# Eight-core hybrid decoder layer: keys and probabilities transposed by TensorE instead of by DMA, retention's squares added and epsilon supplied by VectorE, and the first loads of x asked for together

**Profile.** One profiled execution on the slowest core, in us unless ns is written; L12 is line 12 of the kernel. 1 busy time (PEld: TensorE's weight loads), 2 busy tenths in 40 slices (PEclk: granted clock), 3 DMA queues, 4 the chain that ended last, 5 costly groups with the idle time before them and its releaser, 6 DMA issues.

```text
span 1727.5 us, 24573 instructions; the slowest of 8 cores (1718.8 to 1727.5 us)
## 1 busy us (share of the span) xinstructions
PE 1675.4 (97%) x8162; PEld 796.8 (46%) x8162; DVE 932.0 (54%) x1516; ACT 662.8 (38%) x1048; POOL 314.3 (18%) x341
## 2 busy tenths in 40 slices
PE   5999999999997999999999999999999999999997
PEld 3544444554443544444544444444444444444444
DVE  4547645323568765566667533588743233233257
ACT  5531110221245676657677533244430111111144
POOL 0110001111003544434445444200000000000000
PEclk9999999999999999999999999999999999999998
DMA  7931255566362362223211645842241220420014
GB/s 162 200 51 42 64 126 135 89 97 117 109 197 64 76 114 57 59 51 69 50 38 19 165 136 145 218 105 46 38 68 26 48 37 7 67 37 13 7 49 147
DMA packets 85689, 144.53 MB, mean 84 GB/s; under 512 B 30656, under 2 KB 53184, under 8 KB 80832
## 3 DMA queue, kind: packets, MB, share of 16 engines
q0 software_dynamic: 25344, 62.40, 22.5%
q1 hardware_dynamic: 60224, 80.56, 15.4%
HBM read 165.74 MB, written 33.55 MB: 115 GB/s over the span
## 4 chain that ended last, share of the span: by engine, by line
PE 87%; DMA 5%; DVE 3%; ACT 2%; issue 2%; POOL 0%; DVEq 0%; SPq 0%; ACTq 0%; POOLq 0%
PE bank L1100 35%; PE bank L1140 32%; PE bank L1149 17%; PE bank L1312 2%; DMA W<-f_w 2%; DMA X<-x 1%; DMA WVS<-w_v 1%; DVE XC L1769 1%; DMA TW<-w_tail 1%; DVE X L1578 1%; DVE hT L1578 0%; PE bank L1250 0%; ACT SQN L1346 0%; PE bank L1253 0%; PE bank L1269 0%
## 5 line engine op out<-in xcount | busy, mean ns | idle before, releaser
L1140 PE MATMUL bank<-hT,W 128*128 128x512 bf16 (+1 forms) x2912 | 621.1, 374 | 10.8 <-DMA W<-f_w 6.2
L1140 PEld LDWEIGHTS bank<-hT,W 128*128 128x128 bf16 x2912 | 286.7, 99 | 334.9 <-issue 12.9
L1587 DVE TENSOR_TENSOR HID<-bank,STMP 128x512 bf16<-128x512 f32 (+1 forms) x182 | 122.2, 673 | 397.8 <-PE bank L1140 344.3
L1366 ACT ACTIVATE STMP<-bank 128x512 f32<-128x512 f32 (+1 forms) x182 | 105.6, 583 | 547.3 <-PE bank L1140 545.8
L1149 PE MATMUL bank<-HID,W 128*128 128x512 bf16 (+1 forms) x1448 | 311.9, 374 | 0.4 <-DVE HID L1587 0.4
L1597 DVE SCALAR_TENSOR_TENSOR X<-bank,X 128x512 f32<-128x512 f32 (+1 forms) x264 | 173.2, 673 | 87.1 <-PE bank L1149 86.9
L1149 PEld LDWEIGHTS bank<-HID,W 128*128 128x128 bf16 x1448 | 142.2, 98 | 162.7 <-issue 0.9
L1346 ACT ACTIVATE SQN<-X 128x1024 bf16<-128x1024 f32 (+2 forms) x100 | 85.3, 882 | 136.9 <-DVE X L1597 53.0
L1100 PE MATMUL bank<-hT,RW 128*128 128x512 bf16 x512 | 120.1, 383 | 0.3 <-ACT RSN L1355 0.3
L1100 PE MATMUL bank<-hT,LW 128*128 128x512 bf16 x512 | 120.2, 380 | 0.2 <-DVE SG L1810 0.2
L1100 PE MATMUL bank<-hT,GW 128*128 128x512 bf16 x512 | 119.5, 379 | 0.0
(11 more groups left out here) (184 smaller groups left out, 1802.6 us busy)
## 6 DMA issues: line engine op xcount, KB each, us to landing
W<-f_w POOLq DMA_DIRECT2D x44, 512.0 KB, 6.9
W<-f_w POOLq DMA_DIRECT2D x44, 256.0 KB, 10.0
park<-X SPq DMA_DIRECT2D x8, 1024.0 KB, 4.5
gate_scr<-GU SPq DMA_DIRECT2D x64, 128.0 KB, 2.3
GIN<-gate_scr SPq DMA_DIRECT2D x8, 1024.0 KB, 6.6
X<-park SPq DMA_DIRECT2D x8, 1024.0 KB, 16.1
X<-x SPq DMA_DIRECT2D x7, 1024.0 KB, 10.6
out<-X SPq DMA_DIRECT2D x12, 512.0 KB, 3.3
```

The costliest lines, as they stand in the source:

```text
L1140: ins = e.matmul(b[:, 0:n], w[:, r, k, :], hT(tb, k, o, n), start=k == 0, stop=k == 7)
L1366: e.activation(t, banks[ring.of[("up",) + key + (0,)]][:, 0:n], AF.Silu).then_inc(SILU.sem, SILU.tick(*key))
L1587: e.tensor_tensor(hid(tb, m - FIRST[GRP[m]], o, n), banks[ring.of[("up",) + key + (1,)]][:, 0:n], stmp(key, n), ALU.mult).then_inc(HIDDEN. ...
```

**Old kernel.**

| | before |
|---|---|
| median time of three runs, us | 1728.17 |
| profiled execution: its own time, us | 1729.09 |
| its span in the profile (slowest core), us | 1727.5 |
| spans of the eight cores, us | 1718.8 to 1727.5 |
| granted TensorE clock, cores | 0.991 to 0.995 of full speed |
| TensorE busy (PE) | 1675.4 us, 97%, 8162 matmuls |
| VectorE busy (DVE) | 932.0 us, 54% |
| ScalarE busy (ACT) | 662.8 us, 38% |
| GpSimd busy (POOL) | 314.3 us, 18% |
| chain of waits that ended last | PE 87%, DMA 5%, DVE 3%, ACT 2%, issue 2% |

**Reference program.**

```python
def retention_chunkwise(q, k, v):        # rotary already applied, 4 heads, dk 128, dv 256
    ...
    scores = jnp.einsum('bnihd,bnjhd->bnhij', q, k) * decay[None, None]
    inner = jnp.einsum('bnhij,bnjhe->bnihe', scores, v)
    kv = jnp.einsum('bnjhd,bnjhe,hj->bnhde', k, v, k_decay)
    ...
    return (inner + cross).reshape(B, S, H, dv)

def head_groupnorm(y, g):
    mu = jnp.mean(y, axis=-1, keepdims=True)
    var = jnp.mean(jnp.square(y - mu), axis=-1, keepdims=True)
    yn = (y - mu) * lax.rsqrt(var + EPS)
    ...

def reference(x, mem, ...):              # x: 8 x 2048 x 1024, mem: 8 x 256 x 1024
    for l in range(DEPTH):               # DEPTH = 1
        x = x + 0.5 * swiglu(rmsnorm(x, ffn1_norm[l]), ffn1_w1[l], ffn1_w3[l], ffn1_w2[l])
        h = rmsnorm(x, mix_norm[l])
        u = h @ w_in[l]                  # q, k, v, retention gate, LRU input, LRU gate
        ...
        ret = retention_chunkwise(rotary(q, pos), rotary(k, pos), v)
        ret = head_groupnorm(ret, ret_gn[l])
        y_ret = (jax.nn.silu(g_ret) * ret) @ w_ret_o[l]
        xc = causal_depthwise_conv(x_lru, conv_w[l], conv_b[l])
        hl = rg_lru(xc, ...)
        y_lru = (hl * jax.nn.gelu(g_lru)) @ w_lru_o[l]
        gates = jax.nn.sigmoid(h @ w_branch_gate[l] + b_branch_gate[l])
        merged = gates[..., :D] * y_ret + gates[..., D:] * y_lru
        x = x + merged @ w_out[l]
        hq = rmsnorm(x, xattn_norm[l])
        ...
        sc = jnp.einsum('bshd,bmhd->bhsm', xq, xk) * (X_HD ** -0.5)   # 4 heads, 256 memory tokens
        p = jax.nn.softmax(sc, axis=-1)
        xo = jnp.einsum('bhsm,bmhd->bshd', p, xv).reshape(B, S, D)
        x = x + xo @ w_xo[l]
        x = x + 0.5 * swiglu(rmsnorm(x, ffn2_norm[l]), ffn2_w1[l], ffn2_w3[l], ffn2_w2[l])
    return rmsnorm(x, final_norm)
```

**Patch.** The key transposes (14 units, four 128x128 tiles each) become matmuls against an identity, and VectorE copies the bank to SBUF. The transposes of the probabilities (16 tiles of 128 positions, eight 128x128 tiles each) become matmuls too, in two banks a tile, and ScalarE copies each bank. For retention's sums, VectorE adds the two halves of the squares, one matmul a head instead of three sums them over the partitions, and VectorE adds epsilon, from a table, while it copies the bank to SBUF. The steps of the mixers are put in another order: at their start, in each unit, and in the last unit, which has its own function now. In cross-attention the products of the norm are placed differently among the score steps. At the start the first four loads of x are asked for together, and the fifth waits for the second weight tile instead of the third. The constants for epsilon are built in fewer steps.

```diff
     two, three = ("mix", 2, 0), ("mix", 3, 0)
     yield "banks", 6
-    yield "ropeld", 0, 0
     yield "rstd", two
     yield "lru", 0, 0
-    yield "vproj", 0, 0
     yield from close(three)
     yield "ones", three
     yield from products(two, 0, 4)
+    yield "rstd", three
+    yield "vproj", 0, 0
+    yield "ropeld", 0, 0
+    yield "lru", 0, 1
     yield from products(two, 4, 8)
+    yield "conv", 0
+    yield "glu", 0, 0
+    yield "xcb", 0
+    yield "glu", 0, 1
     yield "qk", 0, 0, 0
-    yield "lru", 0, 1
-    yield "rstd", three
-    yield "conv", 0
-    yield "xcb", 0
+    yield "rgate", 0, 0, 0
+    yield from products(three, 0, 4)
+    yield "vproj", 0, 1
+    yield "lg", 0, 0, 0
+    yield "lg", 0, 0, 1
     yield "qk", 0, 0, 1
-    yield "glu", 0, 0
-    yield from products(three, 0, 4)
-    yield "lg", 0, 0, 0
-    yield "qk", 0, 0, 2
-    yield "glu", 0, 1
-    yield "vproj", 0, 1
-    yield "lg", 0, 0, 1
     yield "gw", 0
     yield "gw", 1
+    yield "rgate", 0, 0, 1
+    yield "vproj", 1, 0
+    yield "lg", 0, 1, 0
     yield from products(three, 4, 8)
-    yield "lg", 0, 1, 0
+    yield "qk", 0, 0, 2
+    yield "rgate", 0, 0, 2
+    yield "rgate", 0, 0, 3
     yield "qk", 0, 0, 3
+    yield "xmul", 0
+    yield "lg", 0, 1, 1
     yield "ropeld", 0, 1
-    yield "lg", 0, 1, 1
-    yield "xmul", 0
+    yield "vproj", 1, 1
 
 
 def after_keys(pn, tn):
@@ -471,140 +477,168 @@
     p, tb = u // 8, u % 8 // 2
     ns = PIECES[u]
     if u:
...
+def last_unit():
+
+    u, ns = 15, PIECES[15]
+    yield "decay", u
+    yield "score", u, 0
+    yield "score", u, 1
+    yield "drive", u
+    yield "vproj", u, 0
+    yield "stcopy", u
+    yield "vproj", u, 1
     yield "retout", u - 1, 0
-    yield "dev", u - 1
-    if more:
-        yield "qk", pn, tn, 0
     for n in ns[:1]:
         yield from gate_piece(n, 0, 1)
-    yield "retout", u - 1, 1
-    if more:
-        yield "lru", u + 1, 0
-    yield "score", u, 0
-    if more:
-        yield "conv", u + 1
-        yield "lru", u + 1, 1
-        yield "xcb", u + 1
-    yield "decay", u
-    yield "drive", u
-    for n in ns[:1]:
         yield from gate_piece(n, 1, 2)
-    yield "vproj", u, 0
-    if more:
-        yield "qk", pn, tn, 1
-    yield "vproj", u, 1
-    yield "score", u, 1
-    yield "stcopy", u
-    for n in ns[:1]:
         yield from gate_piece(n, 2, 3)
-    if more:
-        yield "lg", u + 1, 0, 0
-    yield "lruout", u
-    if more:
-        yield "lg", u + 1, 0, 1
+    yield "dev", u - 1
+    yield "rout", u, 0
+    yield "rout", u, 1
     for n in ns[:1]:
         yield from gate_piece(n, 3, 4)
...
         yield "xprob", i // 4, i % 4
     if i == 14:
         yield "xprob", 3, 3
+    if i > 0:
+        yield "xtrans", (i - 1) // 4, (i - 1) % 4
 
...
+            if tb == 2 and oc in (1, 4):
+                yield "xtrans", 3, 2 + oc // 4
...
                     ins.then_inc(ROUT.sem, ROUT.tick(u, h))
+                elif op == "ktrans":
+                    u, = a
+                    p, d, tb, o = ret(u)
+                    if d == 7:
+                        continue
+                    b = bank(s, (KTOUT, u))
+                    P.wait_ge(CDVE, 1)
+                    P.wait_ge(QKOUT, p, tb, 3)
+                    for h in range(2):
+                        for j in range(2):
+                            i = h * 2 + j
+                            ins = e.matmul(b[:, i * 128:(i + 1) * 128], qk_tile(tb, 2 + h)[:, o + j * 128:o + (j + 1) * 128],
+                                           identb[:, :], start=True, stop=True)
+                    ins.then_inc(KTMM.sem, KTMM.tick(u))
                 elif op == "state":
                     u, = a
                     d = u % 8
                     if d == 7:
                         continue
-                    P.wait_ge(KT_IN[u % 2], u, 1)
+                    P.wait_ge(KTOUT, u)
                     if d:
                         P.wait_ge(STCOPY, u)
                     elif u:
@@ -1272,18 +1340,13 @@
                     ins.then_inc(STATE.sem, STATE.tick(u))
                 elif op == "rsum":
                     u, h = a
-                    hh = 2 * (u // 8) + h
-                    if h == 0:
-                        _, before = sums.take(u, (DEV, u, 0))
-                        for sig, *ev in before:
+                    if u:
+                        P.wait_ge(EPSIN, u - 1)
+                    else:
+                        for sig, *ev in sums_freed:
                             P.wait_ge(sig, *ev)
-                    b = banks[6]
-                    P.wait_ge(CDVE, "sel")
-                    P.wait_ge(SQUARED, u, h)
-                    so = b[:, h * 256:(h + 1) * 256]
-                    e.matmul(so, onesb[:, :], cut(SQ, h * 512, 256), start=True, stop=False, skip_group_check=True)
-                    e.matmul(so, onesb[:, :], cut(SQ, h * 512 + 256, 256), start=False, stop=False, skip_group_check=True)
-                    e.matmul(so, sel[:, hh * 128:(hh + 1) * 128], epsr[:, :], start=False, stop=True,
+                    P.wait_ge(SQADD, u, h)
...
+                elif op == "xtrans":
+                    tb, j = a
+                    P.wait_ge(XPROB, tb, j, 1)
+                    for hf in range(2):
+                        b = bank(s + (hf,), (PXOUT, tb, j, hf))
+                        for c in range(4):
+                            ins = e.matmul(b[:, c * 128:(c + 1) * 128], cut(PEX, (j * 8 + hf * 4 + c) * 128, 128),
+                                           identb[:, :], start=True, stop=True)
+                        ins.then_inc(XTRANS.sem, XTRANS.tick(tb, j, hf))
                 elif op == "xout":
                     tb, oc = a
                     b = bank(s, (XATT, tb, oc))
                     P.wait_ge(VP_IN, "vp")
-                    for j in range(4):
-                        P.wait_ge(PX_IN[j], tb)
+                    P.wait_ge(PXOUT, tb, 3, 1)
                     px = cut(PX, (tb % 2) * KC * TB, KC, TB)
                     mm(b[:, :], [(cut(VP, c * D + oc * 128, 128), px[:, c, :]) for c in range(KC)]).then_inc(
...
                 elif op == "dev":
                     u, = a
-                    if u:
-                        A.wait_ge(RETOUT, u - 1, 1)
-                    else:
-                        A.wait_ge(PROD, ("mix", 3, 0), 7)
-                    A.wait_ge(RSUM, u, 1)
-                    e.activation(RS[:, :], banks[6][:, :], AF.Ln, scale=1.0 / 256.0).then_inc(
+                    A.wait_ge(EPSIN, u)
+                    e.activation(RS[:, :], RS[:, :], AF.Ln, scale=1.0 / 256.0).then_inc(
                         DEV.sem, DEV.tick(u, 0))
                     A.wait_ge(DEV, u, 0)
...
+                elif op == "xtrans":
+                    tb, j = a
+                    if tb == 0:
+                        A.wait_ge(MERGED, 3, 7)
+                    elif tb > 1:
+                        A.wait_ge(XOUT, tb - 2, 7)
+                    px = cut(PX, (tb % 2) * KC * TB, KC, TB)
+                    for hf in range(2):
+                        A.wait_ge(XTRANS, tb, j, hf)
+                        e.activation(px[:, 4 * hf:4 * hf + 4, j * 128:(j + 1) * 128],
+                                     banks[ring.of[s + (hf,)]][:, :].rearrange("p (a b) -> p a b", a=4), AF.Copy).then_inc(
+                            PXOUT.sem, PXOUT.tick(tb, j, hf))
...
+                elif op == "rsum":
+                    u, h = a
+                    V.wait_ge(SQUARED, u, h)
+                    e.tensor_tensor(cut(SQ, h * 512, 256), cut(SQ, h * 512, 256), cut(SQ, h * 512 + 256, 256),
+                                    ALU.add).then_inc(SQADD.sem, SQADD.tick(u, h))
+                elif op == "epsin":
+                    u, = a
+                    if u == 0:
+                        V.wait_ge(CACT, 8)
+                    else:
+                        V.wait_ge(RETOUT, u - 1, 1)
+                    if u == 8:
+                        V.wait_ge(EPS_IN, "eps")
+                    V.wait_ge(RSUM, u, 1)
+                    e.tensor_tensor(RS[:, :], banks[6][:, :], EPT[:, :], ALU.add).then_inc(EPSIN.sem, EPSIN.tick(u))
+                elif op == "ktrans":
+                    u, = a
+                    if u % 8 == 7:
+                        continue
+                    if u >= 2 and (u - 2) % 8 < 7:
+                        V.wait_ge(STATE, u - 2)
+                    elif u == 0:
+                        V.wait_ge(SUMMED, ("mix", 3, 0))
+                    V.wait_ge(KTMM, u)
+                    e.tensor_copy(cut(KT, (u % 2) * 512, 512), banks[ring.of[s]][:, :]).then_inc(KTOUT.sem, KTOUT.tick(u))
...
                     x_load("a", 0, 0, 4, 0, 256)
                     x_load("b", 0, 4, 4, 0, 256)
                     e.dma_start(out=gcol[:, :], in_=gains_d).then_inc(GAINS_IN.sem, GAINS_IN.tick("gains"))
-                    S.wait_ge(X_IN["b"], "b")
                     x_load("q0", 0, 0, 8, 256, 256)
```

(206 more changed lines are left out.)

105 lines of the change are left out of this document (29 added, 76 removed).

**After the run.** About level: a run takes 0.43% more time than it did.

The changed kernel takes 1735.62 us, median of five runs, against 1728.17 us before: a ratio of 1.0043, 95% interval 1.0030 to 1.0057, so 7.5 us slower.

The account below looks back on a forecast made before the run. TensorE was taken to bound the kernel nearly everywhere the change acts. TensorE's work 3.5, new waits 2, mixers' start -6, last units -2, earlier x -2 gave about -5 us: 1723 us, between 1707 and 1738 us.

Parts of the forecast that it names:

- allowance for new waits in cross-attention: Cross-attention: copies added on VectorE and ScalarE, with VectorE already busy 34.09 of 40 us, cause new waits of 2 us.
- The 3.5 us for TensorE's own work: Mixers and cross-attention: 184 added transposes, about 10 us, against 64 removed matmuls, about 7 us; balance some 3.5 us more.
- the price of a matmul in a stage that TensorE fills: TensorE, start to start: 0.11 us for a 256-column matmul, 0.05 to 0.06 us for a 128-column one.
- Taking the DMAs away freed nothing: Mixers and cross-attention: TensorE does not wait for the DMA transposes, so removing them frees nothing by itself.
- Taking 64 matmuls out: TensorE's own work: the 64 matmuls taken out are worth about 7 us.
- the strongest way to the other side: Every unit and score step: VectorE's additional operations delay TensorE some 0.6 us, over 32 places 19 us less gains, 1737 us.
- the norm's sum waits longer: Mixers' start: the norm's sum comes one projection earlier and waits longer; counted within the 6 us back.
- the 6 us: Mixers' start: matmuls placed before the 7.15 us cast wait and a recovering clock, less the norm's longer wait, return 6 us.
- The one for the last units: Mixers' last units: the new order may return 2 us of their 3.3 us.
- The one for asking for x earlier at the program's start: Program's first 40 us: asking for x earlier fills some TensorE idle time, though x and weights share DMA engines; 2 us.

**Why the prediction was wrong.**

The prediction was 1723 us, 5 us faster than before, from the sum 3.5 + 2 - 6 - 2 - 2: more work on TensorE, an allowance for new waits in cross-attention, and gains at the mixers' start, in their last units and at the program's start. Measured were 1735.62 us, 7.5 us slower (ratio 1.0043, interval 1.0030 to 1.0057).

**The main cause.** Two parts of the change cost 13.3 us together, the transposes of the probabilities on TensorE and the add of the squares on VectorE, and its new order of steps gave back about 6. With the probabilities transposed by DMA again the changed kernel took 1728.93 us, 6.7 us less. With the squares summed straight from their two halves, without VectorE's add, it took 1729.02 us, 6.6 us less. With both undone it took 1722.36 us, faster than before (0.9976, 0.9959 to 0.9993). The first cost stood in the sum. Of the 12 us between forecast and measurement the add makes about 10: the 32 matmuls that it replaces were to give 3.5 us, and the exchange cost 6.6 us. The order and the loads make 4 (10 were counted, about 6 came), and 2 us that were allowed for cross-attention did not arise. (The 3.5 us for TensorE's own work are 3 by the prediction's own figures, 10 less 7.)

**Right: the price of a matmul in a stage that TensorE fills.** The prediction took 0.05 to 0.06 us for a 128-column matmul. Cross-attention had no idle time on TensorE before the change, and 128 transposes of 0.055 us lengthened it by 7.2 us, from 111.73 to 118.91 us; by DMA again it was 112.03 us. Taking the DMAs away freed nothing, as was said. The 2 us allowed for VectorE in this stage did not arise. The Trainium skill, in "VectorE: DVE Perf Modes", section "Rules for kernel authors", advises TensorE for a 128x128 transpose where a PSUM destination will do, and a DMA otherwise; this trace shows what the advice leaves to the reader. In the kernel before, TensorE had no wait in cross-attention for the DMAs of the probabilities, nor in the mixers for those of the keys. One of these held SyncE's queue for 1.17 us and landed 5.2 us after it was issued (medians):

```profile
L2196 SPq DMA_TRANSPOSE KT<-QK x28: 1153/1173/2541, 550.9 to 935.1; - x28
...
DMA to landing us min/median/max: 2.3/5.2/18.0
```

The DMAs cost no time, while the shorter way used the one engine that had none to give.

**Wrong, the step that failed: no charge for waits in the mixers.** Taking 64 matmuls out was credited with 7 us in full, and the allowance for waits was put into cross-attention alone; by the prediction's terms the mixers should have become some 12 us shorter (7 for these matmuls, 6 and 2 for the order, less 3 for the keys), and they became 1.7 us longer. Half of the matmuls were replaced by an operation of VectorE between ScalarE's square and TensorE's sum, and TensorE then waited there 6.7 us in six waits, with stretches at half the clock behind two of them. Removing the add, at the price of 32 more matmuls, shortened the mixers from 457.46 to 451.47 us. The prediction did name VectorE's additions as the strongest way to the other side, at 0.6 us in each of 32 places, 19 us and 1737 us in all. The direction was right, and that the measured 1735.62 us lies so near 1737 is luck: there was no even toll. In 26 of the 32 places the sum did not wait at all, and the price lay in a few.

**What made a 0.29 us add cost so much.** The add is short by itself (shortest, median and longest in ns):

```profile
L1913 DVE TENSOR_TENSOR SQ<-SQ x32: 278/289/1878, 566.9 to 972.2; 128x256 bf16<-128x256 bf16 x32
```

In odd units it stood in VectorE's queue behind the three multiplies of the last key's rotation, and those release GpSimd's sum of the same rotation. The timeline after, all engines, unit 1:

```profile
591.74 0.68 DVE L1847 TENSOR_TENSOR T<-bank,CS 64x512 f32<-64x512 f32 x1
...
592.46 1.57 DVE L1913 TENSOR_TENSOR SQ<-SQ 128x256 bf16<-128x256 bf16 x2
592.58 1.29 POOL L2117 TENSOR_TENSOR QK<-T 128x512 bf16<-128x512 f32 x1 [0.65 <-DVE T L1847]
...
592.90 0.27 PE L1349 MATMUL bank<-SQ,onesb 128*128 128x256 bf16 x1 [0.36 <-DVE SQ L1913]
...
594.17 0.27 PE L1349 MATMUL bank<-SQ,onesb 128*128 128x256 bf16 x1 [1.00 <-DVE SQ L1913]
```

The first add is done within 0.4 us; the second ends at 594.03 us, just behind GpSimd's operation (593.87 us). At 926.89 us the same happens, with ends of 928.45 and 928.30 us. This fits what the Trainium skill says in "SBUF — State Buffer", section "SBUF: two separate sides": VectorE and GpSimd share a pair of ports as an exclusive lock, held for a whole instruction, and a VectorE operation with two SBUF inputs needs it against a GpSimd operation that reads SBUF. Most of this trace agrees. Nine of the 32 adds took 0.77 us or more; each ran beside a tensor operation of GpSimd's and ended 0.14 to 0.16 us behind it, and those with no such operation beside them took 0.28 to 0.29 us. A rotation multiply, which reads one operand from PSUM, kept its 0.69 us beside GpSimd (at 590.33 us, GpSimd from 590.12 to 591.38 us). One add fits less well: the longest, in the last unit, began at 970.41 us, before GpSimd's operation (970.86 us) and while GpSimd was issuing a DMA. No run here took GpSimd's operation away, so this cause of the stretching is argued, not shown. Nor did every stretched add cost time: one was stretched in each odd unit from 1 to 13, and TensorE waited for those of units 1, 7 and 13 alone. That the place of the add is what cost the time is shown: with the same adds drawn ahead of that rotation, and of the last gate's copy in the last unit, the kernel took 1728.26 us and its mixers 451.24 us instead of 457.46 us, though pairs were still stretched to 1.63 us.

**Half right: the mixers' start.** Of the wait of 7.15 us for the convolution's cast nothing is left, and the norm's sum waits longer, 2.95 us instead of 1.23 us, as was said. But the 6 us were booked for the start as if it stood alone. With the start's order alone in the kernel before, the time rose to 1731.71 us (ratio 1.0025, 1.0012 to 1.0038): the gates and values drawn ahead were missing in units 0 and 1, where TensorE then waited 4.47 and 1.50 us for the next casts. Only with the units reordered too was it a gain: the whole new order without the new operations brought the mixers from 455.77 to 451.54 us and took 1721.13 and 1723.33 us.

**Wrong, but small: the ends.** Two more terms of 2 us each stood in the sum. The one for the last units did not come: between 900 and 960 us TensorE worked 55.52 us instead of 56.73 us, and in front of the tail it waited 2.74 us for the add and then ran 16 matmuls in 5.1 us instead of 3.5 us. The one for asking for x earlier at the program's start did not come either. In the first 40 us the DMA engines were used less, 0.69 against 0.77, TensorE worked 17.51 us instead of 19.57 us, and by the 36 matmuls that begin at 71.81 us (71.78 us before) the two kernels are level. The chain of waits there, before, then after (start, us, what):

```profile
61.34 3.33 PE bank L1140 x16
64.88 6.91 PE bank L1140 x32
71.78 7.77 PE bank L1149 x36
```

```profile
47.30 17.39 PE bank L1194 x128
64.90 6.91 PE bank L1194 x32
71.81 7.77 PE bank L1203 x36
```

This fits x and the weights sharing the DMA engines, so that bringing one earlier brings the other later: TensorE's longest wait for a tile of weights in the first 100 us was 7.5 us, against 3.6 us before. No run put the loads back alone, so this is not shown.

**What to carry to other kernels.**

Where one engine is busy through a whole stage, moving work onto it from a path that nobody waits for costs that work's full time, however fast the engine does it. Work that is taken off the busy engine pays only if what replaces it has slack: look at how long before its use the replacement stands in the other engine's queue, and at what that queue sets off just before it. An order of steps is a whole: matmuls drawn ahead to fill one wait are taken from in front of the next, so a gain read from one wait holds only if the next ones are checked too.

**What the runs showed of the hardware that was not expected.**

An add of two 128x256 bf16 halves took 0.28 us alone and up to 1.88 us beside an operation of GpSimd's, ending some 0.15 us behind it. After an idle time of 2.74 us TensorE's next sixteen matmuls took 5.1 us (972.97 to 978.11 us), 1.7 us more than at the full clock of 2.4 GHz; the granted clock from 972.9 to 978.2 us was 0.68, so part of them ran at 1.2 GHz. Behind the waits of 1.38 and 1.00 us at 927 and 928 us it was the same (sixteen in 5.1 us, a granted clock of 0.68 from 928.7 to 934 us), but from 559 to 600 us, with waits of 1.13, 1.37, 0.36 and 1.00 us, the granted clock stayed at 1.00. So a wait can cost more than half its length again, and need not; this was left out of the sum.
